# First feed-forward unit of a two-block transformer kernel with the tokens as the stationary operand

## Chip, cores and metric

The kernel runs on one core of one Trainium2 chip, as one launch. The metric is the device time of the whole launch in microseconds (us); the median of several executions is compared. An execution with a profile gives the span (first to last instruction) and the trace from which all rows below are taken. Engines are named as in the profile: PE (TensorE matmuls), PEld (TensorE loads of the stationary operand), DVE (VectorE), ACT (ScalarE), POOL (GpSimd), SP (SyncE, which issues most DMAs).

## Reference, cut to what matters

256 tokens of width 1024 pass through a first transformer block and then a second one. The part that the change touches is the step from the first layer norm after attention into the first feed-forward layer (256 x 1024 by 1024 x 4096):

```
h = layer_norm(DEEPNORM_ALPHA * h + attn_out, ln1_g[l], ln1_b[l])
u = jnp.square(jax.nn.relu(h @ w_ff1[l] + b_ff1[l]))
ffn_out = u @ w_ff2[l] + b_ff2[l]
h = layer_norm(DEEPNORM_ALPHA * h + ffn_out, ln2_g[l], ln2_b[l])
```

## The kernel before, in words

All weights come as a stream of units of 128 x 2048 numbers (1 MB) in a fixed order; a ring of three slots holds them. A unit of `w_ff1` covers 256 output columns and all 8 chunks of 128 input channels. Each unit passes three steps: SP loads it (`load_unit`, released by the lower part of the unit three earlier), ACT rounds it to the fp32r format (`w_hi`, line 784), DVE forms the rest (`w_lo`, line 2034). Activations are kept in the same way as an upper part `x_hi` and a lower part `x_lo`. A product is the sum of three matmul terms, `w_hi`·`x_hi`, `w_lo`·`x_hi` and `w_hi`·`x_lo`, gathered in one PSUM bank. `U_WOUT`, `U_FF` and so on are the first units of a stage; `U_FF`, `U_FF + 1`, `U_FF + 3`, ... are units of `w_ff1`, and `U_FF + 2`, `U_FF + 4`, ... are units of `w_ff2`, of which each sums the squared output of one `w_ff1` unit into the four banks `down`.

There is no scheduler: every engine has its own hand-written order, and semaphores join them. Around the change the order is this.

- PE ends the attention output projection (`wout_tile`, lines 1222 to 1224), token tile 0 first (128 tokens), then token tile 1.
- DVE sums each tile with the residual, takes its mean and variance (lines 2290 to 2297), POOL takes the inverse root (line 687), and DVE writes the normed tile (`normed_ln1`, line 2305), in halves of 512 channels; for tile 1 the first half goes in two quarters.
- PE transposes a normed tile with the identity into the banks `down` (`turn_half`, line 1437). Bank `down[c // 2]` holds chunks `c` and the next one, each with the tokens of both tiles side by side. Between the transposes of the two tiles PE transposes the rotary tables for the second block (line 1689) and runs eight matmuls whose result nobody reads (`keep_busy(up[1], 8)`, line 1425).
- ACT rounds a chunk of both tiles with gain and bias to `x_hi`, 128 x 256 (line 929); it waits for the transposes of tile 1 two chunks at a time. DVE then forms `x_lo` (`lower_affine`, lines 2065 and 2070).
- PE runs `first_unit(U_FF, ...)` (line 1251): weights stationary (128 x 128), both token tiles moving (256 columns); the result has output channels on the partitions. Per chunk come two matmuls with `w_hi` and two with `w_lo`, and after chunk 1 the transposes of the second half of tile 1. Then come 16 matmuls with `x_lo`. `first_unit(U_FF + 1, ..., "last")` follows: 16 with `w_hi`·`x_hi`, 16 with `w_hi`·`x_lo`, 16 with `w_lo`·`x_hi`.
- As soon as `U_FF` is summed, ACT takes relu with the bias (line 940) and the square (line 944), then DVE squares in full precision (line 2335) and forms the lower part (line 2336, semaphore `mid_ready`). In DVE's order these two stand behind the lower parts of the weight units `U_FF + 1` and `U_FF + 2`.
- PE's next unit, `sum_unit(U_FF + 2)` (lines 1216 to 1218, 24 matmuls with 512 columns), waits for `mid_ready`. From there on the loop alternates `joint_unit` (lines 1283 and 1286) and `sum_unit`.

Of the kernel before, what the change touches and what calls it, by code (L numbers as in the profile page):

```python
# [53 lines left out]
UC = UNIT // DC  # L54
WIDE = UNIT // 2
RING = 3
# [5 lines left out]
U_FF = U_WOUT + 4  # L62
# [200 lines left out]
def build(nc, x, w_stream, params, consts, bands, rpb, positions, out):  # L263
    ctx = ExitStack()
    with ctx:
# [3 lines left out]
        def sem(name):  # L269
            return ctx.enter_context(nc.semaphore(name))  # L270
# [183 lines left out]
        sum_off = sem("sum_off")  # L454
        ln1_ready = sem("ln1_ready")
        x_turned = sem("x_turned")
        h_ready = sem("h_ready")
        pool_w_scaled = sem("pool_w_scaled")
        centred = sem("centred")
# [61 lines left out]
        def pcol(name, c, n=1):  # L521
            return par[:, PAR[name] + c:PAR[name] + c + n]
# [25 lines left out]
        def hi_ready(fill, c):  # L548
            return hi_count[fill] + (c // 2 if fill == X_MIXED else c) + 1
# [13 lines left out]
        def turned_chunk(c):  # L563

            return down[c // 2][:, (c % 2) * T:(c % 2 + 1) * T]
# [206 lines left out]
        def _(act):  # L772
# [13 lines left out]
            def next_split(at, n):  # L786
                if n + RING < N_UNITS:
                    split(at, n + RING)
# [134 lines left out]
            load_rows(row_b, 2, row_b_landed)  # L923
            for gr in range(3):
                next_split(STRAIGHT, U_WOUT + gr)
            for c in range(DC):
                if c % 2 == 0:
                    act.wait_ge(x_turned, 4 * TURN_LN1 + c // 2 + 1)
                a.activation(x_hi[X_LN1 % 2][:, c, :], turned_chunk(c), ACT.Identity, bias=pcol("ln1_b", c),
                             scale=pcol("ln1_g", c)).then_inc(x_hi_ready, 1)  # L930
            next_split(STRAIGHT, U_WOUT + 3)

            def relu_square(at, n, j):

# [270 lines left out]
        def _(pe):  # L1205
# [36 lines left out]
            def first_unit(n, fill, low="with", ahead_of_low=None, second_halves=None):  # L1242

                s = n % RING
                pe.wait_ge(*((w_lo_ready, n + 1) if low == "with" else (w_hi_ready, n + 1)))
                if reads_before(n):
                    pe.wait_ge(up_read, reads_before(n))

                def term(w, x, c, first, last):
                    for t in range(2):  # L1250
                        ins = m(up[s][:, t * T:(t + 1) * T], w[:, c * UC + t * P:c * UC + (t + 1) * P], x[:, c, :],  # L1251
                                start=(first and c == 0 and t == 0), stop=(last and c == DC - 1), skip_group_check=True)
                    return ins

                for c in range(DC):
                    if c % 2 == 0 or fill != X_MIXED:
                        pe.wait_ge(x_hi_ready, hi_ready(fill, c))
                    term(hi_of(n), x_hi[fill % 2], c, True, False)
                    if low == "with":
                        term(lo_of(n), x_hi[fill % 2], c, False, False)  # L1260
                    if second_halves is not None and c == 1:
                        second_halves()
                if low == "second":
                    pe.wait_ge(w_lo_ready, n + 1)
                    for c in range(DC):
                        term(lo_of(n), x_hi[fill % 2], c, False, False)
                for c in range(DC):
                    pe.wait_ge(x_ready, DC * fill + c + 1)
                    ins = term(hi_of(n), x_lo[fill % 2], c, False, low != "last")
                if ahead_of_low is not None:  # L1270
                    ahead_of_low()
                if low == "last":
                    pe.wait_ge(w_lo_ready, n + 1)
                    for c in range(DC):
                        ins = term(lo_of(n), x_hi[fill % 2], c, False, True)
                ins.then_inc(unit_done, 1)
# [145 lines left out]
            def keep_busy(bank, count):  # L1422

                for _ in range(count):
                    m(bank[:, 0:P + T], ident_bf[:, :], mask2_bf[:, :], start=True, stop=True, skip_group_check=True)
# [3 lines left out]
                for _ in range(count):  # L1429
                    m(aux[:, 0:P], ident[:, :], ident[:, :], start=True, stop=True, skip_group_check=True)  # L1430

            def turn_half(source, t, q, last, whole=None):

                for c in range(4 * q, 4 * q + 4):
                    if whole is not None and c == 4 * q + 2:
                        pe.wait_ge(*whole)
                    ins = nc.tensor.transpose(down[c // 2][:, (c % 2) * T + t * P:(c % 2) * T + (t + 1) * P],
                                              source[:, t, c * P:(c + 1) * P], ident[:, :])
                    if last and c % 2:
                        ins.then_inc(x_turned, 1)  # L1440

            def turn_first_halves(k_post, fill_bank, count=4):

# [238 lines left out]
            def turn_tables():  # L1682

                pe.wait_ge(trig_ready, 2)
                pe.wait_ge(sin_signed, 1)
                for t in range(TT):
                    for k, table in enumerate((cos2, sin2)):
                        at = (2 * t + k) * P
                        ins = nc.tensor.transpose(aux[:, at:at + P], table[:, t * P:(t + 1) * P], ident[:, :])
                ins.then_inc(tables_turned, 1)  # L1690
# [5 lines left out]
                wout_tile(n, 0).then_inc(wout_done, 1)  # L1696
            for n in (U_WOUT + 2, U_WOUT + 3):
                wout_tile(n, 1).then_inc(unit_done, 1)
            for t in range(TT):
                if t:  # L1700
                    turn_tables()
                    keep_busy(up[1], 8)
                else:
                    for q in range(2):
                        pe.wait_ge(ln1_ready, q + 1)
                        turn_half(s_tok, t, q, False)
            pe.wait_ge(ln1_part, 1)
            turn_half(s_tok, 1, 0, True, (ln1_ready, 3))

            def ln1_second_half():  # L1710

                pe.wait_ge(ln1_ready, 4)
                turn_half(s_tok, 1, 1, True)

            first_unit(U_FF, X_LN1, second_halves=ln1_second_half)

            def ff_units(at, j):
                if j == 1:
                    first_unit(U_FF + 1, X_LN1, "last")
                elif ff_joint(j):  # L1720
                    joint_unit(at, U_FF + 2 * j - 1, X_LN1)
                else:
                    unit(at, U_FF + 2 * j - 1, X_LN1)
                pe.wait_ge(mid_ready, at.pair(j))
                sum_unit(at, U_FF + 2 * j, j - 1, 3, j == 1)
# [1098 lines left out]
```

## Time and profile before

| | us |
|---|---|
| median of three runs | 843.18 |
| lowest and highest of them | 842.82, 843.19 |
| the profiled execution | 843.22 |
| its span | 841.3 |

The profile is of one execution of 843.22 us; 1.92 us of it lie outside the span. Times of rows count from the start of the span. A matmul's shown duration is longer than the distance to the next one, since matmuls overlap; the distance of starts is what a row of many matmuls costs.

### The profile page before, as it was taken

The numbers are of one execution on the slowest core, as the hardware profiler recorded it, in microseconds if no ns is written. First come the engines' busy times: TensorE is split into PE (matmuls) and PEld (weight loads), VectorE is DVE, ScalarE is ACT, GpSimd is POOL, SyncE is SP. The second block draws the span as 40 slices with busy tenths as digits, with TensorE's granted clock in tenths as the row PEclk, the third lists the DMA queues.
The fourth block names the chain that finished last, engine by engine and source line by source line (L and its number), as shares of the span: only waits on it lengthen the run. The fifth ranks groups of instructions, "written<-read, shape, count | busy, mean of one in ns | idle before, by whom it ended". The sixth has DMA issues, their size and how long they took to land.

```text
span 841.3 us, 13779 instructions
## 1 busy us (share of the span) xinstructions
PE 828.2 (98%) x5123; PEld 724.5 (86%) x5123; DVE 654.1 (78%) x914; ACT 483.6 (57%) x714; POOL 127.8 (15%) x146
## 2 busy tenths in 40 slices
PE   8999999999999999999999999999999999999997
PEld 7999999988888888889888888989766988888895
DVE  7799674777856655788788888789876788798885
ACT  5546774445444444466665666467676676566543
POOL 3166420000500000010112000001222011200100
PEclk9999999999999999999999999999999999999999
DMA  8954333646455556526555555543332445555521
GB/s 317 320 204 178 121 113 141 229 169 250 177 211 191 197 196 233 182 90 232 194 201 200 199 192 176 182 151 150 117 134 101 183 167 200 204 195 199 194 108 51
DMA packets 24997, 152.49 MB, mean 181 GB/s; under 512 B 2459, under 2 KB 3955, under 8 KB 9203
## 3 DMA queue, kind: packets, MB, share of 16 engines
q1 hardware_dynamic: 23440, 145.31, 48.5%
q10 hardware_dynamic: 1507, 6.50, 1.9%
q8 instruction: 33, 0.54, 0.3%
q14 instruction: 17, 0.14, 0.1%
HBM read 150.71 MB, written 1.09 MB: 180 GB/s over the span
## 4 chain that ended last, share of the span: by engine, by line
PE 72%; DVE 2%; issue 2%; ACT 1%; POOL 0%; DVEq 0%; POOLq 0%; ACTq 0%
PE ups L1283 19%; PE ups L1286 10%; PE downs L1216 7%; PE downs L1217 7%; PE downs L1218 7%; PE ups L1330 3%; PE ups L1212 2%; PE ups L1211 2%; PE ups L1210 2%; PE ups L1251 1%; PE ups L1895 1%; PE ups L1836 1%; PE ups L1222 1%; PE downs L1369 1%; PE downs L1371 1%
## 5 line engine op out<-in xcount | busy, mean ns | idle before, releaser
L2034 DVE TENSOR_TENSOR w_lo<-w,w_hi 128x2048 fp32r<-128x2048 f32 x133 | 316.1, 2380 | 67.0 <-ACT w_hi L784 64.4
L784 ACT ACTIVATE w_hi<-w 128x2048 fp32r<-128x2048 f32 x133 | 254.3, 1914 | 85.6 <-PE downs L1218 36.4
L1283 PE MATMUL ups<-x_both,w_hi 128*128 128x512 f32 x704 | 220.8, 395 | 0.0
L1286 PEld LDWEIGHTS ups<-x_both,w_lo 128*128 128x128 f32 x704 | 132.2, 188 | 31.0
L1286 PE MATMUL ups<-x_both,w_lo 128*128 128x256 f32 x704 | 138.3, 278 | 0.0
L1210 PE MATMUL ups<-x_both,w_hi 128*128 128x256 f32 x400 | 115.0, 288 | 0.0
L1212 PE MATMUL ups<-x_both,w_lo 128*128 128x256 f32 x400 | 113.2, 283 | 0.0
L1211 PE MATMUL ups<-x_both,w_hi 128*128 128x256 f32 x400 | 113.1, 283 | 0.0
L1283 PEld LDWEIGHTS ups<-x_both,w_hi 128*128 128x128 f32 x704 | 109.1, 189 | 2.0
L1216 PE MATMUL downs<-w_hi,mid 128*128 128x512 f32 x272 | 106.1, 390 | 0.0
L1217 PE MATMUL downs<-w_hi,mid 128*128 128x512 f32 x272 | 106.0, 390 | 0.0
L1218 PE MATMUL downs<-w_lo,mid 128*128 128x512 f32 x272 | 105.8, 389 | 0.0
L2523 DVE SCALAR_TENSOR_TENSOR region<-region,par 128x256 f32<-128x256 f32 x176 | 77.2, 480 | 6.5 <-ACT region L1080 2.3
L1210 PEld LDWEIGHTS ups<-x_both,w_hi 128*128 128x128 f32 x400 | 76.7, 192 | 0.9 <-issue 0.4
L1211 PEld LDWEIGHTS ups<-x_both,w_hi 128*128 128x128 f32 x400 | 76.7, 192 | 0.2
L1212 PEld LDWEIGHTS ups<-x_both,w_lo 128*128 128x128 f32 x400 | 76.6, 192 | 0.0
L750 POOL TENSOR_TENSOR region<-region 128x512 f32<-128x512 f32 x18 | 38.0, 2111 | 246.3 <-DVE region L2523 246.3
L1218 PEld LDWEIGHTS downs<-w_lo,mid 128*128 128x128 f32 x272 | 51.1, 188 | 10.8
L1216 PEld LDWEIGHTS downs<-w_hi,mid 128*128 128x128 f32 x272 | 51.1, 188 | 9.9 <-issue 0.3
L1217 PEld LDWEIGHTS downs<-w_hi,mid 128*128 128x128 f32 x272 | 51.1, 188 | 9.3
L687 POOL TENSOR_TENSOR stat<-stat,neg_half 128x1 f32<-128x1 f32 (+1 forms) x17 | 12.6, 742 | 305.8 <-DVE stat L2297 186.2
L1080 ACT ACTIVATE region<-region,par 128x256 f32<-128x256 f32 x88 | 47.9, 592 | 18.6 <-DVE region L2513 17.8
(260 smaller groups left out, 1175.2 us busy)
## 6 DMA issues: line engine op xcount, KB each, us to landing
w<-w_stream SPq DMA_DIRECT2D x134, 1024.0 KB, 4.8
gates<-vec_store ACTq DMA_DIRECT2D x5, 1024.0 KB, 6.8
region<-rpb SPq DMA_DIRECT2D x2, 768.0 KB, 12.6
gates<-x_in SPq DMA_DIRECT2D x2, 512.0 KB, 4.2
con<-consts SPq DMA_DIRECT2D x1, 801.0 KB, 7.9
result<-res SPq DMA_DIRECT2D x3, 256.0 KB, 2.0
proj<-bands ACTq DMA_DIRECT2D x1, 544.0 KB, 3.4
gates<-vec_store ACTq DMA_DIRECT2D x1, 512.0 KB, 5.8
```

The lines of the kernel that those rows point to most:

```text
L784: a.activation(hi_of(n), w32[s][:, :], ACT.Copy).then_inc(w_hi_ready, 1)
L1080: ins = a.activation(glu_c[kind][:, t, :], glu_u[kind][:, t, 2:T + 2], ACT.Identity, bias=pdyn(f"conv{layer}", col + 3), scale=pdyn(f"conv ...
L1210: m(out_ap, w_hi[slot][:, w_cols:w_cols + P], xl, start=first, stop=False, skip_group_check=True)
L1211: m(out_ap, w_hi[slot][:, w_cols:w_cols + P], xh, start=False, stop=False, skip_group_check=True)
L1212: return m(out_ap, w_lo[slot][:, w_cols:w_cols + P], xh, start=False, stop=last, skip_group_check=True)
L1216: m(out_ap, xl, w_hi[slot][:, w], start=first, stop=False, skip_group_check=True)
L1217: m(out_ap, xh, w_hi[slot][:, w], start=False, stop=False, skip_group_check=True)
L1218: return m(out_ap, xh, w_lo[slot][:, w], start=False, stop=last, skip_group_check=True)
L1283: m(bank, w_hi[s][:, w], x_both[fill % 2][:, k, :, :], start=(k == 0), stop=False, skip_group_check=True)
L1286: ins = m(bank[:, T:2 * T], w_lo[s][:, w], x_hi[fill % 2][:, k, :], start=False, stop=(k == DC - 1), skip_group_check=True)
L2034: v.tensor_tensor(lo_of(n), w32[s][:, :], hi_of(n).bitcast(F32), ALU.subtract).then_inc(w_lo_ready, 1)
L2523: ins = v.scalar_tensor_tensor(out=glu_c[kind][:, t, :], in0=glu_u[kind][:, t, tap:T + tap], scalar=pdyn(f"conv{layer}", col + tap), in1=g ...
```

## The change

The unit `U_FF` is computed with the two operands exchanged, and the two token tiles are treated separately.

- ACT rounds `x_hi` in 16 pieces of 128 x 128 in place of 8 of 128 x 256: first all chunks of tile 0, as soon as tile 0 is transposed (new semaphore `ln1_first_turned`), then all chunks of tile 1.
- PE leaves out the eight filling matmuls. After the table transposes it computes `U_FF` for tile 0 with the tokens stationary (`x_hi` chunk of 128 tokens) and 256 weight columns moving, two matmuls per chunk (`w_hi`, `w_lo`), each chunk behind ACT's semaphore `ln1_first_hi`. Then come the transposes of tile 1 and the same 16 matmuls for tile 1. The result has tokens on the partitions: tile 0 in columns 0 to 255 of the bank, tile 1 in columns 256 to 511.
- `first_two_units` then takes the 16 matmuls `w_hi`·`x_hi` of `U_FF + 1`, the 16 with `x_lo` of `U_FF` (tokens stationary), the 16 with `x_lo` of `U_FF + 1`, four transposes, and the 16 with `w_lo` of `U_FF + 1`.
- When `U_FF` is summed (`first_summed`), ACT copies the bank to `probs[1]` (128 x 512), and the four transposes bring it back into the bank with output channels on the partitions; only then is `U_FF` reported as done to ACT's relu.

The core of the diff:

```diff
+            for c in range(DC):
+                if c % 2 == 0:
+                    act.wait_ge(ln1_first_turned, c // 2 + 1)
+                upper_ln1(c, 0).then_inc(ln1_first_hi, 1)
             for c in range(DC):
                 if c % 2 == 0:
                     act.wait_ge(x_turned, 4 * TURN_LN1 + c // 2 + 1)
-                a.activation(x_hi[X_LN1 % 2][:, c, :], turned_chunk(c), ACT.Identity, bias=pcol("ln1_b", c),
-                             scale=pcol("ln1_g", c)).then_inc(x_hi_ready, 1)
+                upper_ln1(c, 1).then_inc(x_hi_ready, 1)
             next_split(STRAIGHT, U_WOUT + 3)
+            act.wait_ge(first_summed, 1)
+            a.activation(probs[1][:, :], up[U_FF % RING][:, :], ACT.Copy).then_inc(first_copied, 1)
...
-                if t:
-                    turn_tables()
-                    keep_busy(up[1], 8)
...
-            first_unit(U_FF, X_LN1, second_halves=ln1_second_half)
+            def by_token(t, w, x, c, start=False, stop=False):
+                return m(up[U_FF % RING][:, t * UC:(t + 1) * UC], x[X_LN1 % 2][:, c, t * P:(t + 1) * P],
+                         w(U_FF)[:, c * UC:(c + 1) * UC], start=start, stop=stop, skip_group_check=True)
+            for q in range(2):
+                pe.wait_ge(ln1_ready, q + 1)
+                turn_half(s_tok, 0, q, False, first=ln1_first_turned)
+            turn_tables()
+            pe.wait_ge(w_lo_ready, U_FF + 1)
+            pe.wait_ge(up_read, reads_before(U_FF))
+            for c in range(DC):
+                pe.wait_ge(ln1_first_hi, c + 1)
+                by_token(0, hi_of, x_hi, c, start=(c == 0))
+                by_token(0, lo_of, x_hi, c)
             pe.wait_ge(ln1_part, 1)
             turn_half(s_tok, 1, 0, True, (ln1_ready, 3))
+            for c in range(DC):
+                pe.wait_ge(x_hi_ready, hi_ready(X_LN1, c))
+                by_token(1, hi_of, x_hi, c)
+                by_token(1, lo_of, x_hi, c)
+                if c == 1:
+                    pe.wait_ge(ln1_ready, 4)
+                    turn_half(s_tok, 1, 1, True)
+            def first_two_units():
...
+                for c in range(DC):
+                    term(hi_of, x_hi, c, first=True)
+                for c in range(DC):
+                    pe.wait_ge(x_ready, DC * X_LN1 + c + 1)
+                    for t in range(TT):
+                        ins = by_token(t, hi_of, x_lo, c, stop=(c == DC - 1))
+                ins.then_inc(first_summed, 1)
+                for c in range(DC):
+                    term(hi_of, x_lo, c)
+                pe.wait_ge(first_copied, 1)
+                for f in range(2):
+                    for t in range(TT):
+                        ins = nc.tensor.transpose(up[U_FF % RING][:, f * T + t * P:f * T + (t + 1) * P],
+                                                  probs[1][:, t * UC + f * P:t * UC + (f + 1) * P], ident[:, :])
+                ins.then_inc(unit_done, 1)
+                pe.wait_ge(w_lo_ready, n + 1)
+                for c in range(DC):
+                    ins = term(lo_of, x_hi, c, last=True)
+                ins.then_inc(unit_done, 1)
```

## Rows read from the trace of the kernel before

**Rows 1.** The page: busy time of the engines, and DMA issues.
```profile
PE 828.2 (98%) x5123; PEld 724.5 (86%) x5123; DVE 654.1 (78%) x914; ACT 483.6 (57%) x714; POOL 127.8 (15%) x146
...
w<-w_stream SPq DMA_DIRECT2D x134, 1024.0 KB, 4.8
```

**Rows 2.** Timeline of PE: start, length of the row, line, operands, count, idle before.
```profile
179.77 1.03 PE L1437 MATMUL downs<-ident,proj 128*128 128x128 f32 x8
...
181.08 1.46 PE L1425 MATMUL ups<-mask_bf,ident_bf 128*128 128x384 bf16 x8
182.96 0.76 PE L1437 MATMUL downs<-ident,proj 128*128 128x128 f32 x4 [0.42 <-DVE proj L2305]
184.15 0.47 PE L1251 MATMUL ups<-x_both,w_hi 128*128 128x256 f32 x2 [0.42 <-ACT x_both L929]
...
185.18 0.60 PE L1437 MATMUL downs<-ident,proj 128*128 128x128 f32 x4
185.53 0.48 PE L1251 MATMUL ups<-x_both,w_hi 128*128 128x256 f32 x2
185.85 0.40 PE L1251 MATMUL ups<-x_both,w_lo 128*128 128x256 f32 x2
...
188.48 5.92 PE L1251 MATMUL ups<-x_both,w_hi 128*128 128x256 f32 x48
...
196.16 0.40 PE L1216 MATMUL downs<-w_hi,mid 128*128 128x512 f32 x1
...
201.63 0.62 PE L1283 MATMUL ups<-x_both,w_hi 128*128 128x512 f32 x2
```

**Rows 3.** Timeline of ACT in the same stretch.
```profile
183.44 1.93 ACT L929 ACTIVATE x_both<-downs,par 128x256 fp32r<-128x256 f32 x4 [4.26 <-PE downs L1437]
...
187.41 1.93 ACT L784 ACTIVATE w_hi<-w 128x2048 fp32r<-128x2048 f32 x1
190.60 0.84 ACT L940 ACTIVATE region<-ups,par 128x256 f32<-128x256 f32 x2 [1.27 <-PE ups L1251]
191.47 0.63 ACT L944 ACTIVATE mid<-region 128x512 fp32r<-128x512 f32 x1
```

**Rows 4.** Timeline of DVE in the same stretch.
```profile
182.49 1.19 DVE L2305 TENSOR_SCALAR proj<-proj,moments,stat 128x256 f32<-128x256 f32 x3 [0.67 <-POOL stat L687]
184.49 0.88 DVE L2065 SCALAR_TENSOR_TENSOR proj<-downs,par,x_both 128x256 f32<-128x256 f32 x2 [0.81 <-ACT x_both L929]
...
189.74 4.48 DVE L2034 TENSOR_TENSOR w_lo<-w,w_hi 128x2048 fp32r<-128x2048 f32 x2
194.14 0.68 DVE L2335 TENSOR_TENSOR region<-region 128x512 f32<-128x512 f32 x1
194.86 0.69 DVE L2336 TENSOR_TENSOR mid<-region,mid 128x512 fp32r<-128x512 f32 x1
```

**Rows 5.** Groups of ACT by line and shape: count, busy us, mean ns of one, idle.
```profile
L1069 ACT ACTIVATE probs<-ups 128x512 f32<-128x512 f32 x32 | 18.9, 589 | 29.1 <-PE ups L1286 29.1
...
L1038 ACT ACTIVATE x_both<-downs,par 128x256 fp32r<-128x256 f32 x16 | 6.3, 475 | 4.4 <-PE downs L1437 4.4
...
L929 ACT ACTIVATE x_both<-downs,par 128x256 fp32r<-128x256 f32 x8 | 3.9, 564 | 4.5 <-PE downs L1437 4.5
...
L1116 ACT ACTIVATE x_both<-downs,par 128x128 fp32r<-128x128 f32 x8 | 2.2, 389 | 0.0
```

**Rows 6.** Timeline of ACT at two later places where chunks are rounded.
```profile
377.53 1.57 ACT L1038 ACTIVATE x_both<-downs,par 128x256 fp32r<-128x256 f32 x4 [1.41 <-PE downs L1437]
...
564.05 2.16 ACT L1116 ACTIVATE x_both<-downs,par 128x128 fp32r<-128x128 f32 x8
```

**Rows 7.** Timeline of PE near the start of the kernel.
```profile
8.67 2.30 PE L1464 MATMUL downs<-ident,gates 128*128 128x128 f32 x16 [1.60 <-DVE gates L2054]
```

**Rows 8.** Stretches near the start: busy time (instructions) of each engine, then granted TensorE clock, DMA share, GB/s.
```profile
2.00:3.00 1.00, 1.00 (x6) 1.00 (x6) 0.00 (x0) 0.02 (x1) 0.00 (x0) 1.00 0.89 274
...
9.00:10.00 1.00, 1.00 (x11) 0.88 (x9) 0.94 (x3) 1.00 (x1) 0.44 (x3) 1.00 1.08 451
```

More of the change, by code:

```diff
@@ L456, in build @@
         x_turned = sem("x_turned")
+        ln1_first_turned = sem("ln1_first_turned")
+        ln1_first_hi = sem("ln1_first_hi")
+        first_summed = sem("first_summed")
+        first_copied = sem("first_copied")
         h_ready = sem("h_ready")
@@ L925, in _, with upper_ln1 @@
                 next_split(STRAIGHT, U_WOUT + gr)
+            def upper_ln1(c, t):
+                cols = slice(t * P, (t + 1) * P)
+                return a.activation(x_hi[X_LN1 % 2][:, c, cols], turned_chunk(c)[:, cols], ACT.Identity, bias=pcol("ln1_b", c),
+                                    scale=pcol("ln1_g", c))
+            for c in range(DC):
+                if c % 2 == 0:
+                    act.wait_ge(ln1_first_turned, c // 2 + 1)
+                upper_ln1(c, 0).then_inc(ln1_first_hi, 1)
             for c in range(DC):
@@ L1430, in keep_busy_early, with turn_half @@
                     m(aux[:, 0:P], ident[:, :], ident[:, :], start=True, stop=True, skip_group_check=True)
-            def turn_half(source, t, q, last, whole=None):
+            def turn_half(source, t, q, last, whole=None, first=None):
                 for c in range(4 * q, 4 * q + 4):
@@ L1440, in turn_half @@
                         ins.then_inc(x_turned, 1)
+                    elif first is not None and c % 2:
+                        ins.then_inc(first, 1)
             def turn_first_halves(k_post, fill_bank, count=4):
@@ L1698, in _ @@
                 wout_tile(n, 1).then_inc(unit_done, 1)
-            for t in range(TT):
-                if t:
-                    turn_tables()
-                    keep_busy(up[1], 8)
[L1703 to L1706, printed above, removed]
+            def by_token(t, w, x, c, start=False, stop=False):
+                return m(up[U_FF % RING][:, t * UC:(t + 1) * UC], x[X_LN1 % 2][:, c, t * P:(t + 1) * P],
+                         w(U_FF)[:, c * UC:(c + 1) * UC], start=start, stop=stop, skip_group_check=True)
@@ L1708, in _ @@
             turn_half(s_tok, 1, 0, True, (ln1_ready, 3))
-            def ln1_second_half():
-                pe.wait_ge(ln1_ready, 4)
-                turn_half(s_tok, 1, 1, True)
-            first_unit(U_FF, X_LN1, second_halves=ln1_second_half)
+            for c in range(DC):
[5 more added lines that the diff above has]
+                    turn_half(s_tok, 1, 1, True)
@@ new lines, in first_two_units, with term @@
+            def first_two_units():
+                n = U_FF + 1
+                pe.wait_ge(w_hi_ready, n + 1)
+                pe.wait_ge(up_read, reads_before(n))
+                def term(w, x, c, first=False, last=False):
+                    for t in range(2):
+                        ins = m(up[n % RING][:, t * T:(t + 1) * T], w(n)[:, c * UC + t * P:c * UC + (t + 1) * P],
+                                x[X_LN1 % 2][:, c, :], start=(first and c == 0 and t == 0), stop=(last and c == DC - 1),
+                                skip_group_check=True)
+                    return ins
+                for c in range(DC):
[17 more added lines that the diff above has]
+                ins.then_inc(unit_done, 1)
@@ L1717, in ff_units @@
             def ff_units(at, j):
                 if j == 1:
-                    first_unit(U_FF + 1, X_LN1, "last")
+                    first_two_units()
                 elif ff_joint(j):
```

## Prediction

> **What bounds the kernel now.** I read the page first. PE shows 98% of the span busy, every other engine much less [rows 1], so time is won only where PE stands idle or runs matmuls nobody needs, and lost where PE gets a new wait. Next comes PE's timeline around the change [rows 2]. The reader is to see three things in it. From 181.08 to 182.96 PE runs the eight fillers and then idles 0.42 us: 1.88 us in which nothing useful is done, because DVE's normed tile 1 is not there (its first quarter ends about 182.90 [rows 4]). From 184.15 on PE has no gap left: from 188.48 to 196.16 it places 64 matmuls, 0.12 us each. And `sum_unit` starts at 196.16 without idling, although the `mid_ready` it needs came only at 194.86 + 0.69 = 195.55 [rows 4]. So that start has 0.6 us of slack and no more. Last, ACT and DVE in the same stretch [rows 3, 4]: ACT stood idle 4.26 us before it rounds; DVE, once the unit is summed, is busy with two weight units until 194.14.
>
> The sum below is made against the profiled execution: 843.22 us with a span of 841.3, which is within 0.04 us of the median, 843.18.
>
> **What PE saves.** The fillers go, and 16 of the 32 `x_hi` matmuls of `U_FF` move into their place: 16 x 0.12 = 1.92 us is the most this can bring. Exchanging the operands costs nothing by itself: the streamed width is 256 columns either way, and the counts stay (16 + 16 + 16). Loads of the stationary operand overlap as before.
>
> **What ACT's rounding costs.** The trace has no ACT instruction with gain and bias on 128 x 128, so I build it. With gain and bias on 128 x 256 one lasts 0.564 us [rows 5], and four take 1.93 [rows 3], which is a distance of (1.93 - 0.56) / 3 = 0.457. With a gain alone it is 0.475 [rows 5] and (1.57 - 0.475) / 3 = 0.365 [rows 6]. The second parameter column therefore costs 0.09 in both. On 128 x 128 with a gain alone it is 0.389 [rows 5] and (2.16 - 0.389) / 7 = 0.253 [rows 6]. Adding 0.09 gives 0.48 long, 0.343 apart. Bounds: 0.253 below (the bias is free), 0.457 above (half the width saves nothing). I take 0.343, since the 0.09 shows in length and in distance. Sixteen pieces thus cost ACT 5.5 us in place of 3.7, though half of it lies in ACT's idle 4.26 us.
>
> **Tile 0.** Its transposes start at 179.77 [rows 2], 0.11 apart; two are finished at 180.15, and ACT follows 0.10 later, the lag of 182.96 + 0.38 to 183.44 [rows 2, 3]: 180.25. Piece 7 ends at 180.25 + 7 x 0.343 + 0.48 = 183.13. PE follows a rounding by some 0.12 (184.00 to 184.15 before [rows 2, 3]) and needs 0.24 for the pair: 183.49. Were ACT no limit, the 16 would end at 181.08 + 0.08 + 1.92 = 183.08. So tile 1's transposes, which stood at 182.96, start at 183.49: **+0.53**.
>
> These transposes wait behind ACT's reads of tile 0 because PE's order puts the products, each behind its rounding, ahead of them. The rows before show no transpose into a bank that ACT reads at that moment: the ones at 185.18 go to the banks of chunks 4 to 7 while ACT is at chunks 2 and 3 [rows 2, 3]. The Trainium skill, page "PSUM — Partial Sum Buffer", section "PSUM bank collisions raise a hardware error", says two engines must not touch one bank on the same partitions at once; it speaks against the overlap the change would like. By that rule the +0.53 has to be paid as placed; without it the sum would end 0.53 lower, at about 843.6. No run here shows such a collision.
>
> **Tile 1.** ACT starts 0.53 later, 183.97 instead of 183.44. Chunk 1 is rounded at 183.97 + 0.343 + 0.48 = 184.79; PE takes the pairs of chunks 0 and 1 until 185.16, then the four transposes (0.35 and a 0.08 longer next pair, by 185.18, 185.53 and 185.85 [rows 2]). Chunks 4 and 5 are thus turned at 185.54 and ACT, which could have begun chunk 4 at 185.34, begins it at 185.64. Chunk 7 ends at 185.64 + 3 x 0.343 + 0.48 = 187.15, PE's pair at **187.51**. Before, this point was 188.48: of the 1.92 moved, 0.97 is left.
>
> **The terms with x_lo.** PE then has 16 matmuls of `U_FF + 1` (to 189.43) and the 16 `x_lo` of `U_FF` (to 191.35). DVE starts lowering 0.03 after chunk 1, at 184.82 instead of 184.49, and needs 5.25 as before (184.49 to 189.74 [rows 4]): 190.07. PE wants the last chunk at 191.11, so this wait is hidden with 1.0 us to spare; if DVE were later than that, each 0.1 would go straight to the end.
>
> **The way back.** The last of these matmuls starts at 191.23; ACT reacts 0.33 after such a start (188.48 + 15 x 0.12 = 190.27 to relu at 190.60 [rows 2, 3]), at 191.56. Its copy of 128 x 512 costs 0.59 (same shape from PSUM [rows 5]): 192.15. It is hidden behind the 16 `x_lo` of `U_FF + 1`, until 193.27; without that cover PE would wait 0.8 us. Queued behind ACT's new wait are only relu and square, which need the copy anyway; the weight unit `U_FF + 2`, now taken at about 187.0 (187.41 before [rows 3]), stands ahead of it. The four transposes cost PE 0.35 + 0.08 and end at 193.27 + 0.33 + 0.27 = 193.87. PE's remaining 16 run until 195.62: PE alone would be 0.54 earlier than 196.16.
>
> **What is late next.** Relu now starts at 193.97, not at 190.60. Relu and square take 1.50 (190.60 to 191.47 + 0.63 [rows 3]): 195.47. DVE is by then done with its two weight units (190.07 + 4.40 = 194.47), so its 2 us of delay no longer hide anything; it starts at 195.51 and needs 1.41 (194.14 to 194.86 + 0.69 [rows 4]): `mid_ready` at 196.92 instead of 195.55. PE follows 0.06 later (182.90 to 182.96 [rows 2, 4]), at **196.98**, after standing idle for 1.36 us, and its first matmul after a stop takes 0.08 more. Against 196.16 that is 0.82 + 0.08 = **0.90 us later**.
>
> **After that.** The later work hides: `U_FF + 3` is needed at 196.98 + 5.47 (196.16 to 201.63 [rows 2]) = 202.45, and its lower part, behind `mid_ready` on DVE, ends about 199.3. No DMA is added or moved; SP's load of `U_FF + 4` is released by DVE's first weight unit at 192.3, lands 4.8 later [rows 1], about 197.1, and ACT wants it at about 198.7. PE waits for nothing else, so the 0.90 goes to the end: 843.22 + 0.90 = **844.1 us**.
>
> **Rivals.**
> - *The bias costs ACT nothing* (distance 0.253, length 0.389). Then tile 0 ends at 183.08, tile 1's `x_hi` at 186.5, and the same chain puts `sum_unit` at about 196.05: **843.1**. For it: the 128 x 128 rows. Against it: 0.365 against 0.457 on the wider shape.
> - *The rounding is no faster for being half as wide* (0.457): tile 0 ends at 184.37, tile 1 at 189.01, 1.50 later than in my sum: +2.40, **845.6**, slower by 0.28%. It counts as slower (1.69 us) from a distance of about 0.40 on. For it: twice the instructions have fixed costs. Against it: 0.365 to 0.253 between the widths with a gain alone.
> - *The way back is hidden* and PE sets the pace: 843.22 - 0.54 = **842.7**. It needs relu, square and DVE 1.36 us faster than their rows; against it, none of their shapes changes. Even with the rounding of the first rival, PE alone would start `sum_unit` at 194.6, a gain of 1.5 us, which is under the bound for faster.
> - *PE becomes slow after the new idle time.* Near the start a slice of 1 us holds 6 matmuls of 128 columns, later ones 11 [rows 8]; if `sum_unit` ran at that ratio it would lose 5.47 x (11 / 6 - 1) = 4.6 us more: **848.7**. Against it: the idle 1.60 before 8.67 [rows 7] is longer than 1.36, and the slice from 9.00 on shows 11 matmuls and a granted clock of 1.00, the 2.4 GHz level [rows 8]. The Trainium skill, page "TensorE: Matmul & The Clock Gate", section "What's actually happening", says the slow clock is the default and activity releases it, which makes taking out fillers suspect; the trace shows a granted clock of 1.00 after a longer stop.
>
> **How the numbers follow.** Within 0.2% (1.69 us) is about what a measurement of this kernel can tell from no change. Chances: my sum with small errors of lags, 843.6 to 844.7, 0.62; free bias 0.14; full-cost rounding or something between 0.40 and it 0.08; way back hidden, wholly or half, 0.09; slow PE 0.03; something not seen 0.04. Slower by over 0.2%: 0.07 of the third, 0.03 of the slow PE, 0.01 of the rest, 0.11. Faster by over 0.2%: 0.02, from the unseen. Same: 0.87. The range reaches down to the free bias and up into the third case, 842.9 to 845.3; it leaves out the hidden way back, the slow PE and the ends of the others, under 2 in 10.
>
> **What would show it.** In the new profile: ACT's 128 x 128 roundings 0.34 apart; tile 1's transposes near 183.5; `x_hi` of `U_FF` done near 187.5; the copy near 191.6; relu near 194.0; PE idle for about 1.4 us before line 1216's first matmul near 197.0, released by DVE. The prediction is wrong if that idle time is missing or double, if PE stands in the `x_lo` terms, or if the granted clock falls below 1.00 behind it.

## Result and profile after

The changed kernel takes 844.38 us (median of 22 runs, 843.56 to 845.66), the kernel before 843.18 in the same comparison (22 runs, 842.68 to 844.70). The ratio is 1.0013, 95% interval 1.0007 to 1.0019: slower by about 1.2 us, which is inside the 0.2% that counts as no change. The prediction was 844.1, range 842.9 to 845.3. The profiled execution took 843.92 us with a span of 842.1.

The page after, busy time of the engines; PE has four matmuls fewer than in [rows 1] (eight fillers out, four transposes in), ACT nine instructions more:

```profile
PE 828.8 (98%) x5119; PEld 725.5 (86%) x5119; DVE 654.1 (78%) x914; ACT 487.0 (58%) x723; POOL 128.2 (15%) x146
```

PE's timeline of the changed stretch, the counterpart of [rows 2] (start, length of the row, line, operands, count, idle before):

```profile
179.35 1.03 PE L1452 MATMUL downs<-ident,proj 128*128 128x128 f32 x8
...
180.58 0.36 PE L1718 MATMUL ups<-w_hi,x_both 128*128 128x256 f32 x1
...
183.07 0.60 PE L1452 MATMUL downs<-ident,proj 128*128 128x128 f32 x4
184.00 0.39 PE L1718 MATMUL ups<-w_hi,x_both 128*128 128x256 f32 x1 [0.33 <-ACT x_both L933]
...
187.01 2.08 PE L1749 MATMUL ups<-x_both,w_hi 128*128 128x256 f32 x16
188.93 2.08 PE L1718 MATMUL ups<-w_hi,x_both 128*128 128x256 f32 x16
190.85 2.08 PE L1749 MATMUL ups<-x_both,w_hi 128*128 128x256 f32 x16
192.77 0.60 PE L1766 MATMUL ups<-ident,probs 128*128 128x128 f32 x4
193.13 2.16 PE L1749 MATMUL ups<-x_both,w_lo 128*128 128x256 f32 x16
196.42 0.50 PE L1231 MATMUL downs<-w_hi,mid 128*128 128x512 f32 x1 [1.14 <-DVE mid L2393]
...
202.02 0.61 PE L1298 MATMUL ups<-x_both,w_hi 128*128 128x512 f32 x2
```

ACT in the same stretch, against [rows 3]:

```profile
179.77 2.91 ACT L933 ACTIVATE x_both<-downs,par 128x128 fp32r<-128x128 f32 x8 [1.02 <-PE downs L1452]
183.49 3.13 ACT L933 ACTIVATE x_both<-downs,par 128x128 fp32r<-128x128 f32 x8 [0.81 <-PE downs L1452]
186.50 1.92 ACT L788 ACTIVATE w_hi<-w 128x2048 fp32r<-128x2048 f32 x1
191.05 0.60 ACT L946 ACTIVATE probs<-ups 128x512 f32<-128x512 f32 x1 [2.63 <-PE ups L1718]
193.41 0.84 ACT L955 ACTIVATE region<-ups,par 128x256 f32<-128x256 f32 x2 [1.76 <-PE ups L1766]
194.28 0.64 ACT L959 ACTIVATE mid<-region 128x512 fp32r<-128x512 f32 x1
```

DVE, against [rows 4]:

```profile
189.04 0.61 DVE L2127 TENSOR_SCALAR x_both<-proj,par 128x256 fp32r<-128x256 f32 x2
189.57 4.49 DVE L2091 TENSOR_TENSOR w_lo<-w,w_hi 128x2048 fp32r<-128x2048 f32 x2
194.95 0.69 DVE L2392 TENSOR_TENSOR region<-region 128x512 f32<-128x512 f32 x1 [0.90 <-ACT mid L959]
195.68 0.69 DVE L2393 TENSOR_TENSOR mid<-region,mid 128x512 fp32r<-128x512 f32 x1
```

Read from the bottom up: PE idles 1.14 us in front of `sum_unit` and waits for DVE, DVE had idled 0.90 us and waited for ACT's square, ACT had idled 1.76 us and waited for the transposes back, and these stood behind 32 matmuls. Before, PE went into `sum_unit` without a gap [rows 2].

To compare executions I cut the span in two. The **stage** runs from the first transpose of tile 0 to the first matmul of `joint_unit`; the **rest** is what follows. (The stage's start moves between 179.34 and 180.37 from kernel to kernel although nothing ahead of it was edited, and two traces of the changed kernel, after and e10, have 179.35 and 180.00; so it is left out.) The view of stretches gives the stage whole, before and then after: length, busy time (instructions) of PE, PEld, DVE, ACT and POOL, granted TensorE clock, DMA share, GB/s.

```profile
179.77:201.63 21.86, 21.02 (x149) 18.94 (x148) 19.47 (x31) 12.23 (x17) 0.55 (x1) 1.00 0.38 138
```

```profile
179.35:202.02 22.67, 21.20 (x146) 19.29 (x144) 19.29 (x31) 14.79 (x26) 0.55 (x1) 1.00 0.32 116
```

The stage is 0.81 us longer, at a granted clock of 1.00 in both, the 2.4 GHz level. The rest is 841.3 - 201.63 = 639.67 before and 842.1 - 202.02 = 640.08 after: another 0.41, far from the edit. (Spans are shown to 0.1 us, so a rest is good to 0.05.) Both together, 1.22, come to the difference of the medians, 1.20.

### The profile page after: what moved, and what is told of

Read it like the earlier page. It is cut to its first block, busy times and chain, and to the rows that moved or that the text cites. A ratio compares the mean times of both kernels' runs of the same rounds, so it can differ in the third digit from the quotient of the medians.

```text
span 842.1 us, 13780 instructions
## 1 busy us (share of the span) xinstructions
PE 828.8 (98%) x5119; PEld 725.5 (86%) x5119; DVE 654.1 (78%) x914; ACT 487.0 (58%) x723; POOL 128.2 (15%) x146
## 3 DMA queue, kind: packets, MB, share of 16 engines
HBM read 150.71 MB, written 1.09 MB: 180 GB/s over the span
## 4 chain that ended last, share of the span: by engine, by line
PE 89%; DVE 3%; ACT 3%; issue 2%; DMA 1%; POOL 1%; DVEq 0%; POOLq 0%; SPq 0%; ACTq 0%
PE ups L1298 19%; PE ups L1301 9%; PE downs L1231 7%; PE downs L1232 7%; PE downs L1233 7%; PE ups L1225 5%; PE ups L1227 5%; PE ups L1226 5%; PE ups L1237 2%; PE ups L1345 2%; PE ups L1239 1%; PE ups L1238 1%; PE ups L1527 1%; PE ups L1952 1%; PE ups L1893 1%
```

## Experiments

For every kernel: stage and rest from its profile, then the median and the ratio to the kernel before with its 95% interval. Kernels e1 to e4, e5 to e8, e9 with e10, and e11 with e12 were each timed beside runs of the kernel before, whose medians there were 843.37, 843.32, 843.25 and 843.26. In every row the change of stage and rest together lies inside the interval of the ratio, but these intervals are 1.0 to 1.9 us wide. The readings below go by the two columns, which are of one execution each; the stage repeats within 0.06 (22.67 and 22.61 in two traces of the changed kernel).

Two things stand beside the columns. The profiled executions of e1, e2 and e5 were among their shortest (spans 0.8 to 1.05 us under their medians), so their rest may be lower than usual. And the time outside the span, 1.8 to 1.9 us in the traces, was over 2.05 us, up to 3.44, in 29 of the 113 executions of the nine kernels with 5119 PE matmuls (after, e1, e2, e5 to e8, e10, e12), but at most 1.97 in all 159 recorded executions of the kernels with another count. Why stays open. The medians contain it, and it is not the exchange of operands, since e12 shows it too.

| kernel | stage | rest | median | ratio |
|---|---|---|---|---|
| before | 21.86 | 639.67 | 843.18 | |
| after | 22.67 | 640.08 | 844.38 | 1.0013 (1.0007 to 1.0019) |
| e1 | 21.67 | 639.67 | 843.53 | 1.0004 (0.9995 to 1.0013) |
| e2 | 21.63 | 639.93 | 844.00 | 1.0009 (0.9998 to 1.0020) |
| e3 | 21.70 | 639.64 | 843.10 | 0.9995 (0.9986 to 1.0004) |
| e4 | 21.84 | 639.67 | 843.44 | 1.0003 (0.9993 to 1.0013) |
| e5 | 22.43 | 639.73 | 844.52 | 1.0016 (1.0007 to 1.0025) |
| e6 | 22.65 | 639.68 | 844.67 | 1.0015 (1.0006 to 1.0024) |
| e7 | 21.04 | 639.62 | 842.62 | 0.9994 (0.9985 to 1.0003) |
| e8 | 20.40 | 640.03 | 842.37 | 0.9989 (0.9980 to 0.9998) |
| e9 | 21.49 | 639.68 | 842.91 | 0.9995 (0.9986 to 1.0003) |
| e10 | 22.61 | 640.09 | 844.79 | 1.0016 (1.0006 to 1.0027) |
| e11 | 22.65 | 639.71 | 843.92 | 1.0007 (0.9998 to 1.0017) |
| e12 | 21.84 | 640.27 | 843.97 | 1.0012 (1.0002 to 1.0021) |

**e1: the way back earlier.**

```diff
-                for c in range(DC):
+                for c in range(DC // 2):
                     term(hi_of, x_lo, c)
                 pe.wait_ge(first_copied, 1)
...
                 ins.then_inc(unit_done, 1)
+                for c in range(DC // 2, DC):
+                    term(hi_of, x_lo, c)
```

> The four transposes that bring U_FF back stand after 8 instead of 16 matmuls of U_FF + 1. Theory (the way back is the new wait: copy, transposes, relu, square and DVE's two steps end after PE's own work): relu starts 0.96 us earlier, 13.1 instead of 14.06 us after the first transpose of tile 0; DVE's squaring is then held by its two weight units until 14.7, so sum_unit starts near 16.2 instead of 17.07, PE idles about 0.4 instead of 1.14, and the time falls by about 0.9 us, to that of the kernel before (ratio 0.9999). Rival (the late x_hi of tile 1 alone sets the end, the order behind it does not matter): no change, ratio 1.0011 to 1.0013. Rival (the copy of 0.6 us is no longer covered): PE stands before the transposes and less than 0.3 us is won.

The stage is 21.67, 1.00 shorter than after the change. PE's timeline at `sum_unit`:

```profile
195.55 0.50 PE L1231 MATMUL downs<-w_hi,mid 128*128 128x512 f32 x1 [0.18 <-DVE mid L2395]
```

The idle time falls from 1.14 to 0.18 us (expected 0.4), for eight matmuls (0.96 us) moved behind the transposes. The wait in front of `sum_unit` is therefore the tail of the way back, not a cost of the exchanged matmuls.

**e2: the first halves rounded with gain alone** (the bias comes in through `x_lo`).

```diff
-                return a.activation(x_hi[...][:, c, cols], turned_chunk(c)[:, cols], ACT.Identity, bias=pcol("ln1_b", c),
-                                    scale=pcol("ln1_g", c))
+                return a.activation(x_hi[...][:, c, cols], turned_chunk(c)[:, cols], ACT.Copy, scale=pcol("ln1_g", c))
```

> ACT rounds gain times normed token without the bias; the bias goes into x_lo by the sum that DVE makes anyway, so only the products of w_lo with the bias are left out. Theory (the 16 roundings set the pace of both tiles): distance of two roundings 0.25 instead of 0.347 us; tile 0's products end at 3.25 instead of 3.72 us after the first transpose, x_hi of tile 1 ends 0.93 earlier, and all behind it with it: sum_unit near 16.15 instead of 17.07, time 0.9 us less, ratio to before 0.9999. Rival (PE or DVE sets the pace there, not ACT): under 0.3 us, ratio 1.001.

ACT's row for the eight pieces of tile 0:

```profile
179.76 2.17 ACT L933 ACTIVATE x_both<-downs,par 128x128 fp32r<-128x128 f32 x8 [1.02 <-PE downs L1451]
```

2.17 in place of 2.91: with the lengths that the prediction used, (2.17 - 0.39) / 7 = 0.254 apart against (2.91 - 0.48) / 7 = 0.347. The second parameter column costs the 0.09 that the prediction built from other shapes. (The function is `Copy` here, as in the rows with a gain alone in the kernel before, and `Identity` with the bias; no run separates the two.) Stage 21.63, 1.04 shorter. The rest is 0.26 over that of before, as is told in the last section. The ratio came out at 1.0009 where 0.9999 was expected; its interval still holds that.

**e3: no way back** (copy and transposes left out, `U_FF` reported as done at its last `x_lo` matmul).

```diff
-            act.wait_ge(first_summed, 1)
-            a.activation(probs[1][:, :], up[U_FF % RING][:, :], ACT.Copy).then_inc(first_copied, 1)
...
-                ins.then_inc(first_summed, 1)
+                ins.then_inc(unit_done, 1)
...
-                pe.wait_ge(first_copied, 1)
-                for f in range(2):
-                    for t in range(TT):
-                        ins = nc.tensor.transpose(...)
-                ins.then_inc(unit_done, 1)
```

> Leaves out ACT's copy and the four transposes; relu reads the bank with tokens still on the partitions, so the feed-forward output is another one. Theory: relu starts at 11.7 instead of 14.06 us after the first transpose of tile 0, but DVE's squaring waits for its two weight units until 14.7, so mid_ready comes near 16.1 and sum_unit near 16.2: 0.9 us less than the changed kernel, not the 2.36 of relu, and PE still idles about 0.8. Rival (the way back costs its full length): sum_unit starts when PE is ready, 15.3, 1.7 us less, ratio to before 0.999.

Stage 21.70, 0.97 shorter than after the change: no more than e1 wins by moving the transposes, and only 0.16 under the kernel before. DVE's timeline shows why, and PE's what follows:

```profile
189.99 4.48 DVE L2083 TENSOR_TENSOR w_lo<-w,w_hi 128x2048 fp32r<-128x2048 f32 x2
194.39 0.68 DVE L2384 TENSOR_TENSOR region<-region 128x512 f32<-128x512 f32 x1
```

```profile
195.85 0.50 PE L1229 MATMUL downs<-w_hi,mid 128*128 128x512 f32 x1 [0.61 <-DVE mid L2385]
```

ACT's relu is early (191.44), but DVE squares only when its two weight units are done, and PE still idles 0.61. Behind the way back stands a second limit, DVE's order.

**e4: the kernel before without its fillers.**

```diff
-                    keep_busy(up[1], 8)
```

> The kernel before without the eight filling matmuls and with nothing in their place. Theory (filling is hidden behind DVE's normed tile 1 and the clock keeps its level over such a stop): PE idles about 1.9 instead of 0.42 us, granted clock stays 1.00, ratio 1.0000 within 0.0005. Rival (without filling PE falls to the slower level): the following 96 matmuls of 256 columns at up to double distance, several us more, ratio 1.003 or above, and a granted clock below 1.00 in the stretch behind.

```profile
183.17 0.76 PE L1437 MATMUL downs<-ident,proj 128*128 128x128 f32 x4 [1.71 <-DVE proj L2304]
...
188.68 5.92 PE L1251 MATMUL ups<-x_both,w_hi 128*128 128x256 f32 x48
```

PE idles 1.71 us (expected 1.9) and the stage stays at 21.84, with a granted clock of 1.00. The fillers gave nothing in this place, and an idle of this length did not slow what came behind it: from these transposes to the 48 matmuls PE takes 188.68 - 183.17 = 5.51 us, and 188.48 - 182.96 = 5.52 before [rows 2].

**e5: all of tile 1 transposed at once**, in place of its second half behind chunk 1.

```diff
             turn_half(s_tok, 1, 0, True, (ln1_ready, 3))
+            pe.wait_ge(ln1_ready, 4)
+            turn_half(s_tok, 1, 1, True)
...
-                if c == 1:
-                    pe.wait_ge(ln1_ready, 4)
-                    turn_half(s_tok, 1, 1, True)
```

> The changed kernel, but PE transposes the second half of tile 1 right behind the first, while it waits for ACT anyway, and not behind chunk 1. Theory (ACT's distance of 0.347 us sets tile 1): only ACT's pause of 0.2 before chunk 4 goes; the 0.44 that PE saves there is swallowed by ACT. From tile 0's first transpose to the first matmul behind sum_unit (the stage) 22.4 instead of 22.67 us. Rival (PE sets tile 1): 22.2.

```profile
183.56 2.90 ACT L933 ACTIVATE x_both<-downs,par 128x128 fp32r<-128x128 f32 x8 [0.81 <-PE downs L1452]
```

ACT's row for tile 1 shrinks from 3.13 to 2.90 and equals that of tile 0: the pause of ACT between chunks 3 and 4 was 0.23. Stage 22.43.

**e6: the copy made twice.**

```diff
             act.wait_ge(first_summed, 1)
+            a.activation(probs[2][:, :], up[U_FF % RING][:, :], ACT.Copy)
             a.activation(probs[1][:, :], up[U_FF % RING][:, :], ACT.Copy).then_inc(first_copied, 1)
```

> The changed kernel with ACT's copy made twice, first into another tile that is not read. Theory (the copy is covered by the 16 matmuls of U_FF + 1 with x_lo, 1.1 us to spare): ACT busy 0.5 longer, stage 22.67 as before, ratio as that of the changed kernel, 1.0011 to 1.0013. Rival (the copy is on the path): stage 23.2.

```profile
191.76 0.60 ACT L946 ACTIVATE probs<-ups 128x512 f32<-128x512 f32 x1 [2.61 <-PE ups L1719]
192.25 0.59 ACT L947 ACTIVATE probs<-ups 128x512 f32<-128x512 f32 x1
194.11 0.84 ACT L956 ACTIVATE region<-ups,par 128x256 f32<-128x256 f32 x2 [1.27 <-PE ups L1767]
```

The second copy eats 0.49 of ACT's wait (1.76 to 1.27) and the stage stays at 22.65. The copy is covered by PE's 16 matmuls, as predicted.

**e7: e1, e2 and e5 together.**

> Three edits together: the way back behind 8 matmuls, rounding without the bias, tile 1 transposed at once. Theory: relu starts 11.6 us after tile 0's first transpose, square ends at 13.1, but DVE stands in its two weight units until 14.0, so mid_ready comes at 15.4 and sum_unit at 15.5; PE, ready at 14.2, idles about 1.2. Stage 21.1 against 21.86 of the kernel before and 22.67 of the changed one, ratio 0.999. Rival (gains of the edits add up: 1.0, 1.0 and 0.3): stage 20.4.

Stage 21.04. The single gains (1.00, 1.04, 0.24) would sum to 20.4 and do not, since after the first two DVE's weight units are the limit: ACT's square ends at 193.06, DVE squares only at 193.72, behind them. PE's row shows the wait again, shorter than the 1.2 expected.

```profile
195.18 0.50 PE L1230 MATMUL downs<-w_hi,mid 128*128 128x512 f32 x1 [0.80 <-DVE mid L2393]
```

**e8: e7, and DVE squares ahead of its second weight unit**; the first `sum_unit` takes its 16 terms with `w_hi` first and its 8 terms with `w_lo` last.

```diff
             next_split(STRAIGHT, U_WOUT + 2)
-            next_split(STRAIGHT, U_WOUT + 3)
...
             relu_square(STRAIGHT, 0)
+            next_split(STRAIGHT, U_WOUT + 3)
...
-                sum_unit(at, U_FF + 2 * j, j - 1, 3, j == 1)
+                if j == 1:
+                    first_sum_unit(U_FF + 2)
+                else:
+                    sum_unit(at, U_FF + 2 * j, j - 1, 3, False)
```

> As the last, and DVE squares U_FF ahead of the lower part of the weight unit U_FF + 2, while the first sum_unit takes its 8 matmuls with that lower part last. Theory (DVE's order is the last wait left): mid_ready at 14.6 us after tile 0's first transpose, sum_unit at 14.7, PE idles about 0.4, the lower part of U_FF + 2 at 16.8 is ahead of its use at 18.4; stage 20.3, 1.6 us under the kernel before, ratio 0.998. Rival (the weight unit that now comes later holds sum_unit or the units behind): stage 21 or more, or PE idle at the next unit.

```profile
195.20 3.92 PE L1787 MATMUL downs<-w_hi,mid 128*128 128x512 f32 x16 [0.18 <-DVE mid L2412]
198.96 1.98 PE L1787 MATMUL downs<-w_lo,mid 128*128 128x512 f32 x8
```

Stage 20.40, 1.46 shorter than before and 2.27 shorter than after the change. With 842.37 us, ratio 0.9989 (expected 0.998), it lies 0.11% under the kernel before: below 1 over the whole interval, but inside the 0.2% that counts as no change.

**e9: the kernel before with e2's rounding (128 x 256) and e5's transposes**, weights still stationary.

> The kernel before with two of the edits that need no exchange of operands: tile 1 transposed at once, x_hi rounded without the bias (128 x 256, which goes into x_lo). Theory: PE's four transposes move into its wait for ACT, 0.36 us less on PE, mid_ready still ahead of sum_unit: stage 21.5 against 21.86; so about 1.1 us of the last kernel's gain (stage 20.40) belong to tile 0's products in place of filling, once nothing waits behind them. Rival (the two edits alone explain the gain): stage near 20.4.

Stage 21.49. So 0.37 of e8's gain could be had without exchanging operands; the other 1.09 (21.49 - 20.40) came with tile 0's products in the place of the fillers and the orders behind them. No kernel puts tile 0's products there with the weights stationary, so that this takes the exchange of operands is not shown.

**e10: the changed kernel once more**, to see whether the late 0.41 was chance.

> The changed kernel once more, on the chip of the run beside it. Theory: stage 22.67 within 0.05, ratio 1.0010 to 1.0014; what its one trace showed behind the stage (0.4 us more than before) is chance of an execution and not part of the change, so the rest of the span after the stage is 639.7 as in the kernel before. Rival (something behind the stage got slower too): rest 640.1 again.

Stage 22.61 as expected, but the rest is 640.09 again. My theory that it was chance fell. The extra time lies in the second block, at its first `sum_unit`, whose first two matmuls are, before and then after:

```profile
674.38 0.40 PE L1216 MATMUL downs<-w_hi,mid 128*128 128x512 f32 x1
674.62 0.40 PE L1217 MATMUL downs<-w_hi,mid 128*128 128x512 f32 x1
```

```profile
675.08 0.50 PE L1231 MATMUL downs<-w_hi,mid 128*128 128x512 f32 x1
675.42 0.39 PE L1232 MATMUL downs<-w_hi,mid 128*128 128x512 f32 x1
```

From the end of the stage to the second of them PE takes 674.62 - 201.63 = 472.99 us before and 675.42 - 202.02 = 473.40 after: the whole 0.41. In after, e8, e10 and e12 PE waits there for DVE (0.28 us in after; the distance of the two matmuls grows by the other 0.10), at the end of a chain of ACT, POOL and DVE that follows a weight unit on ACT. ACT's row for that unit, before and then after:

```profile
663.96 1.92 ACT L784 ACTIVATE w_hi<-w 128x2048 fp32r<-128x2048 f32 x1 [1.91 <-DMA w<-w_stream]
```

```profile
665.51 1.92 ACT L788 ACTIVATE w_hi<-w 128x2048 fp32r<-128x2048 f32 x1 [3.03 <-DMA w<-w_stream]
```

SP issued that load at 659.10 and at 659.52: ACT starts 4.86 us behind the issue before, 5.99 after.

**e11: the changed kernel with four fillers in PE's idle time ahead of `sum_unit`; e12: the kernel before with four fillers in place of eight.**

```diff
+                if j == 1:
+                    keep_busy(up[(U_FF + 2) % RING], 4)
                 pe.wait_ge(mid_ready, at.pair(j))
```

```diff
-                    keep_busy(up[1], 8)
+                    keep_busy(up[1], 4)
```

> The changed kernel with four of the old filling matmuls put back, where PE stands idle 1.14 us before the first sum_unit (4 x 0.18 = 0.73 us, hidden). Question: why does the weight load issued at 659.52 in the changed kernel land after 5.9 us and not 4.8? In all twelve traces so far one 16 KB packet of the queue named instruction (q8) falls near it: 0.4 us after the issue in the kernel before and in the one without bias in the old order (landing 4.9 to 5.0), 4.5 us after it in the two without way back or filling (5.0 to 5.1), but 0.9 to 1.0 us after it in the eight with the way back (5.4 to 6.0), just where the load's own packets begin. Theory A: the packet holds up that load, and its place follows from the number of PE instructions; from before to after PE lost 4 matmuls net, and the packet came 0.5 us later. Four more put it back: packet at about +0.4, landing 4.8 to 5.1, rest of the span 639.7; stage 22.67 as in the changed kernel; time about 0.4 us under the changed kernel, ratio to before about 1.001. Theory B: the packet is a bystander and the way back itself makes the load late: landing 5.9, rest 640.1.

> The kernel before with four filling matmuls in place of eight; no way back, nothing else changed. Stage 21.86 as before (PE then idles 1.1 us where it idled 0.42). Theory A (the instruction packet holds up the load): PE has the same count of matmuls as in the changed kernel, so the packet moves from 0.4 to about 0.9 us after the issue of the load near 659, and the load lands after 5.4 to 6.0 us in place of 4.8 to 5.0; the rest of the span is between 639.7 and 640.1, above 639.7 only if the landing is over 5.9. Theory B (the way back makes the load late): landing 4.8 to 5.1, rest 639.67.

Both landings come out as theory A has it. The DMA view of two microseconds around the issue of that load shows, in before, after, e11 and e12, the packet of the queue called instruction (packets, MB, share of the 16 engines' time) and the time from issue to landing of the load:

```profile
q8 instruction: 1, 0.02, 2.9%
issues: line engine op xcount, KB each, median us to landing
w<-w_stream SPq DMA_DIRECT2D x1, 1024.0 KB, 4.8
```

```profile
q8 instruction: 1, 0.02, 5.2%
issues: line engine op xcount, KB each, median us to landing
w<-w_stream SPq DMA_DIRECT2D x1, 1024.0 KB, 5.9
```

```profile
q8 instruction: 1, 0.02, 3.1%
issues: line engine op xcount, KB each, median us to landing
w<-w_stream SPq DMA_DIRECT2D x1, 1024.0 KB, 4.9
```

```profile
q8 instruction: 1, 0.02, 2.8%
issues: line engine op xcount, KB each, median us to landing
w<-w_stream SPq DMA_DIRECT2D x1, 1024.0 KB, 6.0
```

With four fillers more the changed kernel lands its load after 4.9 us and its rest falls from 640.08 to 639.71; with four fewer the kernel before lands it after 6.0 and its rest grows from 639.67 to 640.27, and no operand was exchanged in it. The medians of the spans over all executions agree: 842.5 (after) and 842.75 (e10) for the changed kernel, 842.05 for e11; 841.5 for the kernel before, 841.9 for e12. Two expectations missed: e12's packet begins 1.64 us behind the issue, not 0.9, and its rest is 640.27, not at most 640.1 (0.17 of it comes from elsewhere, as the last section tells). The stage times are those expected (22.65 and 21.84).

## Why the prediction was right, step by step

Predicted and measured, in us from tile 0's first transpose (179.77 in the prediction's clock, 179.35 after):

| step | predicted | measured |
|---|---|---|
| distance of ACT's roundings | 0.343 | 0.347 |
| tile 1's transposes | 3.72 | 3.72 |
| `x_hi` of `U_FF` done | 7.74 | 7.66 |
| ACT's copy | 11.79 | 11.70 |
| relu | 14.20 | 14.06 |
| `sum_unit` | 17.21 | 17.07 |
| PE idle in front of it | 1.36 | 1.29 (1.14 in the row) |

- **What PE saves, tile 0, tile 1.** Right. The rounding sets the pace of both tiles, and e2 shows by how much: with the 0.09 of the bias column gone the stage loses 1.04.
- **The transposes behind ACT's reads.** PE ran tile 1's transposes at 183.07, behind ACT's last read of tile 0 (179.77 + 2.91 = 182.68), as placed. No kernel here let them overlap, so what an overlap would do stays open.
- **The terms with `x_lo`.** Hidden as said: DVE's last chunk is lowered at 189.65, PE takes it at about 190.61 (188.93 + 14 x 0.12). Spare 0.96, predicted 1.0.
- **The way back.** The copy is covered (e6), and the cost is where the transposes stand in PE's order: e1 takes back 1.00 by moving them eight matmuls ahead, and e3 no more by leaving them out.
- **What is late next.** Relu, square and DVE's two steps, now in the open. The sizes were near: the row's 1.14 counts from the shown end of the last matmul, the forecast 1.36 from the moment at which the next one could start, and by that count 1.29 was measured (196.42 - 193.13 - 0.08 - 16 x 0.12). The lags were a few hundredths shorter than I took them. The term of 0.08 for the first matmul after a stop came out at 0.10 or so (the second matmul of `sum_unit` follows after 0.34 in e10, 0.23 apart otherwise). The stage grew by 0.81, forecast 0.90.
- **"PE waits for nothing else, so the 0.90 goes to the end."** This step failed by 0.41: 0.81 + 0.41 is 1.22, not 0.90. The time stays inside the range only because its upper part was left for a slower rounding; as to this delay that is luck. "No DMA is added or moved" holds for the kernel's own DMAs only. The four matmuls that PE lost moved one load of its instructions, and that delayed a weight load some 480 us later, at a place where ACT's start had less than 0.8 us of slack (e11, e12).
- **The rivals.** A free bias would give 843.1; e2 makes it free, and its stage is 0.23 under that of before, the forecast 0.1 (its median, 844.00, is not under it). Half width without gain is refuted by 0.347 against 0.457. The hidden way back needed 1.36 us that no shape gave; e3 shows that with it gone DVE's order stands behind it. A slow PE after the idle time did not appear: granted clock 1.00 after 1.14 us, and after 1.71 us in e4. The clock alone is a weak sign, since it also reads 1.00 in the early slice of six matmuls that this rival was built on [rows 8]; the distances are the strong one: `sum_unit` takes 202.02 - 196.42 = 5.60 us against 5.47 before, 0.10 of the difference at its first matmul, and e4 loses nothing behind its stop.

So the gain went in three places. Of the 1.92 us, 1.05 was left when `x_hi` of `U_FF` was done (8.71 before, 188.48 - 179.77, to 7.66); the other 0.87 went to ACT's 16 roundings (e2, with shorter ones, has it done at 185.98 - 179.34 = 6.64). From there to the end of the stage the 1.05 and 0.81 more were lost, 1.86 in all: leaving the way back out returns 0.97 of it (e3), and the other 0.89 stays in e3, where DVE squares behind two weight units and PE starts `sum_unit` at 195.85 though it could at 195.08 (193.16 + 16 x 0.12). The moved instruction load added about 0.4. The new order is worth 1.09 us (e8 against e9) once the bias is out of the rounding, the transposes stand earlier and DVE squares first.

## What to carry to other kernels

Before moving work into an engine's idle time, follow the next consumer's chain: here PE's free time was real, but the result came out turned, and the two extra steps stood in front of a start that had 0.6 us of slack. Halving a piece does not halve its cost (0.457 to 0.347 for half the width), so a finer order has to win more than the added pieces cost. And when a few tenths of a per cent appear far from an edit, look at the instruction queue's packets in the DMA view before calling it noise.

## What the runs showed of the hardware that was not expected

**A load of PE's instructions can hold up a weight load.** In every trace one 16 KB packet of the queue named instruction (q8) falls near the weight load issued at about 659. Its place goes with PE's count of matmuls: it begins when PE has started 4124 to 4126 of them in eleven traces, 4131 in e12 and 4149 in e3 and e4 (why later in these three stays open). The load's landing goes with its place. The load's own first packets begin 0.95 to 0.98 us behind the issue in all 14.

| kernels | PE matmuls | packet begins behind issue | ACT starts behind issue | `sum_unit`'s second matmul behind issue | rest |
|---|---|---|---|---|---|
| before, e9, e11 | 5123 | 0.38 to 0.46 | 4.86 to 5.03 | 15.52 | 639.67 to 639.71 |
| e3, e4 | 5115 | 4.50 to 4.56 | 5.00 to 5.06 | 15.51 to 15.52 | 639.64 to 639.67 |
| e1, e2, e5, e6, e7 | 5119 | 0.91 to 1.00 | 5.36 to 5.74 | 15.51 to 15.65 | 639.62 to 639.93 |
| after, e8, e10 | 5119 | 0.89 to 1.02 | 5.93 to 6.04 | 15.84 to 15.94 | 640.03 to 640.09 |
| e12 | 5119 | 1.64 | 6.08 | 15.98 | 640.27 |

The column before the last shows what the late landing costs PE. It is nothing as long as ACT starts by 5.58 us behind the issue (e7). From 5.71 on (e1, later by 0.10) every hundredth goes through: 0.32 in e8, 0.38 in after, 0.42 in e10, 0.46 in e12. In e2 it is 0.13. The rest of e2 and e12 holds some 0.17 more that has nothing to do with this load: near 595 one instruction of DVE (`small<-small,neg_sink`, 128 x 2) takes 0.40 us in these two and 0.23 in before and after.

The load ends in 16 small packets. In the nine kernels of the last three rows, where the instruction packet begins beside the load's first ones or soon after, 15 of them begin by about 4.5 us and the last one 0.4 to 1.1 us behind them; in the other five all 16 have begun by 4.6. The instruction packet itself takes 0.88 to 1.72 us. That moving it moves the landing is shown both ways, by e11 and e12, whose edits touch PE alone. That the one late small packet is that of the DMA engine which carries the instruction packet fits its size, but the trace as read here does not name the engine.

The Trainium skill, page "Runtime: NRT & Kernel Launch", section "Instruction fetch mechanics", says that instructions are refilled in blocks of 16 KiB through the sequencer's own DMA queue, at a cost that is mostly hidden. The size agrees with the packets of 16384 bytes here. PE shows no gap at this packet in any of the 14 kernels; the cost fell on the weight load. That load was not held up in five kernels, in e6 and e7 its delay cost PE nothing, and in the other seven it cost 0.10 to 0.46 us later on.
